# Modulation columns summed by VectorE under the first feed forward, reciprocals spread by GpSimd and one transpose, decays of the scan moved ahead of the latent attention

## The chip, the core and the metric

One core of a Trainium2 chip runs the whole program. The metric is the device time of one execution in microseconds (us). The engines run side by side, each its own instruction stream in order, and meet at semaphores: PE (TensorE, matrix products; PEld is its weight load), DVE (VectorE), ACT (ScalarE), POOL (GpSimd), and SP (SyncE), which issues the transfers of weights.

## What is computed

Two transformer blocks, one behind the other, in float32. The first (two layers) is a differential attention with a block-sparse attention and a gated convolutional feed forward. The second has two layers over a context and a latent stream of 256 tokens each. Every layer of it is modulated: six vectors per stream come from a product of a condition vector with a wide matrix, and scale, shift and gate the norms.

```python
for i in range(DEPTH):                                  # second block, DEPTH = 2
    ml = jnp.split(s_lat @ w_ada[i] + b_ada[i], 6, axis=-1)
    mc = jnp.split(s_ctx @ w_ada[i] + b_ada[i], 6, axis=-1)
    u_lat = modulate(h_lat, g_pre_mix[i], ml[0], ml[1])
    u_ctx = modulate(h_ctx, g_pre_mix[i], mc[0], mc[1])
    # layer 0: RWKV scan and window attention; layer 1: neighbourhood and global attention
    o_lat, o_ctx = mixer(u_ctx, u_lat, ...)
    h_lat = h_lat + ml[2] * rms_norm_2(o_lat, g_post_mix[i])
    f_lat = sqrelu_mlp(modulate(h_lat, g_pre_ff[i], ml[3], ml[4]), w_ff1[i], w_ff2[i])
    h_lat = h_lat + ml[5] * rms_norm_2(f_lat, g_post_ff[i])
    if i < DEPTH - 1:                                   # the context ends after layer 0's feed forward
        h_ctx = h_ctx + mc[2] * rms_norm_2(o_ctx, g_post_mix[i])
        f_ctx = sqrelu_mlp(modulate(h_ctx, g_pre_ff[i], mc[3], mc[4]), w_ff1[i], w_ff2[i])
        h_ctx = h_ctx + mc[5] * rms_norm_2(f_ctx, g_post_ff[i])
return h_lat
```

Of layer 1 the shift, the scale and the gate of the feed forward and the gate of the mixer are used for the latent stream alone; the context needs only shift and scale of the mixer. With 512 columns in a block, the modulation of a layer has 12 blocks.

## The kernel before

**Weights.** All weights come through a ring of four raw slots of 1 MB (128 partitions by 2048 floats). `chunks` lists the pieces in the order of use, and SP loads piece g when `release[g - 4]` has happened. To reach float32 precision with fast products a piece is split: ScalarE writes its rounded high part into one of three high slots (L377), VectorE subtracts it from the raw slot so that the low part remains (L388), and TensorE makes three products of each pair (L404 to L406). Pieces in the set `whole` are not split. `ahead_act(act, g)` and `ahead_dve(dve, g)` split every piece up to list index g; the stages call them with the index of the piece in hand plus `HIGH` = 3, between their own instructions, so these calls set where in the streams of ScalarE and VectorE a split stands. `parts` on TensorE waits for the split.

**Modulation.** Blocks 16 to 23 of the modulation (of layer 1: all but the mixer's shift and scale) are made under the two B attentions. `plan_ada` puts 16 whole pieces into the list. In each of the 16 attention units `ada_pe` multiplies half a block for four quarters of the rows at once (L1254); every second unit ScalarE copies the row out (`ada_act`, L1261), TensorE turns it into a column and sums the quarters (`ada_turn`, L1268), and VectorE adds the bias (`ada_dve`, L1274).

**Attention.** `Attention` runs over units of 128 queries of two heads; `tensor`, `vector` and `scalar` are its streams on the three engines. Per unit: scores on TensorE (L864), maximum on VectorE (L943 in the latent attention attBl, L948 and L952 in the context attention attBc), exponential on ScalarE (L1049), reciprocal of the sum on VectorE (L963), turn of the probabilities on TensorE (L876), a copy on ScalarE (L1064), values (L899). In "featured" units the values come out with features on the partitions, so the reciprocals must lie along the free axis: TensorE spreads them with two products of a broadcast reciprocal with the identity (L903), VectorE copies that out of PSUM and multiplies (L1003, L1007). 48 units are featured: eight in each layer of the first block, and all eight of attBl, attBc, attC and attD.

**Under the attentions.** Hooks put the preparation of the scan beside the units: in attBl `decays_dve` at units 0 and 1 (L1999 to L2005), `kd_dve` from unit 2 (L2014, L2015); in attBc products of keys and rates on GpSimd (L2081) and turns on TensorE (L2039, L2046). Ahead of attBl stands the projection projB, where VectorE makes running sums (L1915).

**Feed forward of layer 0.** It runs in eight eighths: ff1_e has two pieces (two tiles of hidden features each), ff2_e has two. TensorE goes ff1_0, ff1_1, ff2_0, ff1_2, ff2_1, ... , ff1_7, ff2_6, ff2_7. ff1_0 is made by stream: context tiles first, with the turns of the latent norm (L633) between them. Ahead of it is the output projection with `mix0.vector`; behind it, `add_last` and the projection proj1_k of layer 1, also by stream, with `keep_busy` fillers (L793) while the latent norm is made (VectorE L623, L669, L681).

## Time and profile before

| what | value |
|---|---|
| median of three runs | 1936.65 us (1934.16 to 1938.49) |
| the profiled execution | 1936.78 us, of it the span from first to last instruction 1934.9 us |
| mean granted TensorE clock | 0.995 of full speed |
| busy PE, PEld | 1869.8 us (97%), 1559.3 us (81%) |
| busy DVE, ACT, POOL | 1105.8 us (57%), 861.6 us (45%), 211.9 us (11%) |
| stage attBl, from 833.95 to 874.93 | 40.98 us |
| stage attBc, from 874.93 to 912.30 | 37.37 us |

A time line row gives start, length, engine, line, operation, output and input with their sizes, and in brackets how long the engine had been idle ahead of it and what ended that. Idle time of an engine that is not the last one in its stage costs nothing.

### The profile page before, as it was taken

What the parts mean: (1) busy time and instruction counts of PE and PEld (TensorE: products, weight loads), DVE (VectorE), ACT (ScalarE), POOL (GpSimd) and SP (SyncE); (2) the same over time, 40 slices, a digit from 0 to 9 for tenths busy, and PEclk for the clock granted to TensorE, in tenths of its full rate; (3) what the DMA queues carried; (4) which work ended last, traced back from release to release, by engine and by line L of the source; (5) the groups of instructions that cost most, each with busy time, mean ns of one, the idle gap of its engine ahead of it and who ended that gap; (6) DMA issues with size and microseconds to landing.
All of it is one profiled execution on the core that took longest, in us unless ns stands there. A gap on an engine that the chain in (4) does not pass through costs nothing. (4 is left out here: it accounts for less than half of the span.)

```text
span 1934.9 us, 37112 instructions
## 1 busy us (share of the span) xinstructions
PE 1869.8 (97%) x15824; PEld 1559.3 (81%) x15824; DVE 1105.8 (57%) x1835; ACT 861.6 (45%) x1559; POOL 211.9 (11%) x249
## 2 busy tenths in 40 slices
PE   7999999999999999999999999999999999899998
PEld 5768998776899788756898888888887798579986
DVE  6566774566667554476557665444444565546643
ACT  5465653446656542465322335322222254655532
POOL 2101221110122100103122211000000011000000
PEclk9999999999999999999999999999999999899999
DMA  7777665467766541353000042333332234024653
GB/s 267 250 256 224 189 183 175 166 227 263 223 166 195 175 142 55 115 174 110 26 4 4 4 151 65 104 119 98 100 107 88 66 99 139 25 88 133 194 180 124
DMA packets 219354, 264.68 MB, mean 137 GB/s; under 512 B 14214, under 2 KB 153782, under 8 KB 214711
## 3 DMA queue, kind: packets, MB, share of 16 engines
q1 hardware_dynamic: 218603, 261.49, 42.4%
q8 instruction: 126, 2.06, 0.4%
q10 hardware_dynamic: 588, 0.82, 0.1%
q14 instruction: 37, 0.30, 0.0%
HBM read 261.20 MB, written 1.09 MB: 136 GB/s over the span
## 5 line engine op out<-in xcount | busy, mean ns | idle before, releaser
L404 PE MATMUL acc<-rounded,rounded 128*128 128x512 f32 (+1 forms) x2552 | 875.1, 343 | 9.6 <-DVE rounded L684 4.1
L405 PE MATMUL acc<-rounded,rounded 128*128 128x512 f32 (+1 forms) x2552 | 867.0, 340 | 0.0
L406 PE MATMUL acc<-rounded,rounded 128*128 128x512 f32 (+1 forms) x2552 | 866.8, 340 | 0.0
L388 DVE TENSOR_TENSOR rounded<-arena,rounded 128x2048 fp32r<-128x2048 f32 (+1 forms) x194 | 434.3, 2241 | 285.9 <-ACT rounded L377 285.8
L404 PEld LDWEIGHTS acc<-rounded,rounded 128*128 128x128 f32 x2552 | 480.6, 188 | 80.1 <-issue 14.7
L405 PEld LDWEIGHTS acc<-rounded,rounded 128*128 128x128 f32 x2552 | 480.7, 188 | 60.0 <-issue 1.9
L406 PEld LDWEIGHTS acc<-rounded,rounded 128*128 128x128 f32 x2552 | 480.5, 188 | 60.0
L377 ACT ACTIVATE rounded<-arena 128x2048 fp32r<-128x2048 f32 (+1 forms) x194 | 362.9, 1873 | 341.6 <-PE acc L406 296.4
L1624 DVE SCALAR_TENSOR_TENSOR arena<-acc,pcol,arena 128x254 f32<-128x254 f32 (+1 forms) x176 | 76.8, 478 | 52.3 <-ACT arena L1605 50.8
L2200 PE MATMUL sc<-arena 64*64 64x64 f32 x2560 | 94.7, 221 | 8.8 <-DVE arena L2350 7.7
L2764 ACT ACTIVATE arena<-acc 128x512 f32<-128x512 f32 (+1 forms) x64 | 31.4, 490 | 159.6 <-PE acc L406 159.6
L2200 PEld LDWEIGHTS sc<-arena 64*64 64x64 f32 x2560 | 85.0, 134 | 16.5 <-DVE arena L2350 8.9
L2200 PE MATMUL acc<-arena 64*64 64x64 f32 (+1 forms) x2496 | 91.7, 229 | 2.6 <-issue 1.0
L2200 PEld LDWEIGHTS acc<-arena 64*64 64x64 f32 x2496 | 88.0, 134 | 5.4 <-issue 3.5
L2778 DVE TENSOR_TENSOR arena<-arena 128x512 f32<-128x512 f32 (+1 forms) x64 | 35.6, 557 | 99.1 <-ACT arena L2764 99.1
L1605 ACT ACTIVATE arena<-acc,pcol 128x256 f32<-128x256 f32 x88 | 44.9, 561 | 105.9 <-PE acc L406 105.9
L2603 POOL TENSOR_TENSOR stat<-stat,half 128x1 f32<-128x1 f32 x12 | 8.1, 679 | 688.2 <-DVE stat L2742 688.1
L1049 ACT ACTIVATE arena<-acc,stat 128x256 f32<-128x256 f32 (+2 forms) x128 | 66.1, 523 | 31.3 <-DVE stat L943 20.1
L864 PE MATMUL acc<-arena 64*128 64x256 f32 (+2 forms) x256 | 57.4, 504 | 6.2 <-ACT arena L1049 5.7
L2669 DVE TENSOR_TENSOR arena<-arena,acc 128x512 f32<-128x512 f32 x48 | 32.4, 684 | 51.1 <-PE acc L406 51.1
L1638 POOL TENSOR_TENSOR arena<-arena 128x256 f32<-128x256 f32 x44 | 36.1, 821 | 214.6 <-ACT arena L1609 214.6
L864 PEld LDWEIGHTS acc<-arena 64*128 64x128 f32 x256 | 22.6, 193 | 40.1 <-issue 24.9
(265 smaller groups left out, 1691.6 us busy)
## 6 DMA issues: line engine op xcount, KB each, us to landing
arena<-in_w_ff SPq DMA_DIRECT2D x64, 1024.0 KB, 5.4
arena<-in_w_ada SPq DMA_DIRECT2D x48, 1024.0 KB, 5.1
arena<-in_w_up SPq DMA_DIRECT2D x88, 512.0 KB, 5.1
arena<-in_w_in SPq DMA_DIRECT2D x24, 1024.0 KB, 5.3
arena<-in_w_down SPq DMA_DIRECT2D x20, 1024.0 KB, 5.0
arena<-in_w_out SPq DMA_DIRECT2D x16, 1024.0 KB, 5.1
arena<-in_w_in_even SPq DMA_DIRECT2D x9, 1024.0 KB, 5.3
arena<-in_w_in_odd SPq DMA_DIRECT2D x8, 1024.0 KB, 5.2
```

The lines of the kernel that those rows point to most:

```text
L377: act.activation(r32(high_slot(c)[:, 0:size(c)]), raw_slot(c)[:, 0:size(c)], ACT.Copy).then_inc(high_made, 1)
L388: dve.tensor_tensor(r32(w), w, r32(high_slot(c)[:, 0:size(c)]), ALU.subtract).then_inc(split_made, 1)
L404: pe.matmul(ps, ah, bh, start=first, stop=False)
L405: pe.matmul(ps, ah, bl, start=False, stop=False)
L406: return pe.matmul(ps, al, bh, start=False, stop=last)
L864: pe.matmul(ps[:, 0:self.width(u)], self.q(u, m), self.k(u, m), start=True, stop=True).then_inc(acc_full, 1)
L1049: act.activation(self.prob[:, u % 2, m, 0:w], bank("acc", f)[:, 0:w], ACT.Exp, bias=self.neg_max[:, 2 * u + m:2 * u + m + 1], scale=-1.0 i ...
L1605: act.activation(conv[:, i % 2, s, :], ps[:, s * SEQ:(s + 1) * SEQ], ACT.Identity, bias=col("conv_b", l * 2 * FT + s * FT + i), scale=conv ...
L1624: ins = dve.scalar_tensor_tensor(c, ps[:, s * SEQ:(s + 1) * SEQ - back], conv_col(l, j, i, s), c, ALU.mult, ALU.add)
L1638: pool.tensor_tensor(gT[1][:, i, :], act_g[:, i % 2, :], conv[:, i % 2, 1, :], ALU.mult).then_inc(g_full, 1)
L2200: ins = pe.matmul(out[h], lhsT[h], rhs[h], start=start, stop=stop)
L2778: dve.tensor_tensor(lo, lo, lo, ALU.mult).then_inc(hid_squared, 1)
```

## The change

It has three parts.

1. **The modulation of blocks 16 to 23 leaves the attentions.** `plan_late` puts one whole piece ahead of each ff1_e and each ff2_e, 16 in all. VectorE's `late_dve` takes the 128x512 quarters of a late piece, multiplies each by a scalar per partition (the latent condition alone) and adds them up, eight steps per block in a chain; it does so directly ahead of the split of the piece two places behind the late one. TensorE's `late_pe` sums over the partitions with a column of ones, once per block, inside the next ff1 (for the last block inside the last round); `late_add` adds the bias. The gains and gates are made in two places instead of one, and the gates of layer 1 are turned between proj1_k and the rest of that projection.
2. **The spread of the reciprocals** is made by GpSimd, which copies each pair out to 128x128 (`widen`), and by one transpose on TensorE. In attBc GpSimd's eight products are put between the widenings.
3. **`decays_dve`** is called behind the running sums of projB, and `kd_dve` begins at unit 0 of attBl.

```diff
+        def plan_late():
+
+            n = len(late_chunk)
+            view = I["w_ada_2"][1].rearrange("(k p) n -> p k n", p=P)
+            c, k0 = 512 * (4 + n // 2), 4 * (n % 2)
+            late_chunk.append(len(chunks))
+            whole.add(len(chunks))
+            chunks.append(view[:, k0:k0 + 4, c:c + 512])
+            release.append((late_read, n + 1))
+            if n % 2:
+                stage(("late", n // 2), tr=1)
...
                 c = split_chunks[n]
+                late_dve(dve, c)
                 dve.wait_ge(high_made, n + 1)
...
-        stage("attBl", acc=16, tr=16 + 4, sc=8 + 4)
-        plan_ada(range(16, 20), lambda n: sc_at["attBl"] + 3 * n)
-        stage("attBc", acc=16, tr=8 + 4 + 8, sc=8 + 4)
-        plan_ada(range(20, 24), lambda n: sc_at["attBc"] + 3 * n)
+        stage("attBl", acc=16, tr=16, sc=8)
+        stage("attBc", acc=16, tr=8 + 8, sc=8)
...
         def plan_ff1(e):
+            plan_late()
             stage(("ff1", e), acc=ET)
...
         def plan_ff2(e):
+            plan_late()
             stage(("ff2", e), acc=8)
...
-                pe.wait_ge(att_comb, self.base + u + 1)
-                for m in range(2):
-                    ins = pe.matmul(ps[m * HD:(m + 1) * HD, P:2 * P], self.recip[:, 2 * u + m:2 * u + m + 1].broadcast_to([P, HD]), ident,
-                                    start=True, stop=True, tile_position=(0, m * HD))
+                i = self.featured.index(u)
+                pe.wait_ge(att_wide, self.spread_units + i + 1)
+                ins = pe.transpose(ps[:, P:2 * P], self.wide[:, i % 2, :], ident)
...
+            def widen(self, pool, before=None):
+
+                for i, u in enumerate(self.featured):
+                    if before and u in before:
+                        before[u]()
+                    pool.wait_ge(att_comb, self.base + u + 1)
+                    if i >= 2:
+                        pool.wait_ge(att_spread, self.spread_units + i - 1)
+                    pool.tensor_copy(self.wide[:, i % 2, :].rearrange("p (m e) -> p m e", m=2),
+                                     self.recip[:, 2 * u:2 * u + 2].unsqueeze(2).broadcast_to([P, 2, HD])).then_inc(att_wide, 1)
...
+        def late_dve(dve, c):
+
+            while late_done[0] < len(late_chunk) and late_chunk[late_done[0]] + 2 <= c:
...
+                for k in range(4):
+                    s = silu_c[:, 4 * (n % 2) + k, 0:1]
+                    if n % 2 == 0 and k == 0:
+                        ins = dve.tensor_scalar(late_sum, w[:, k, :], s, None, ALU.mult)
+                    else:
+                        ins = dve.scalar_tensor_tensor(late_sum, w[:, k, :], s, late_sum, ALU.mult, ALU.add)
+                    if k < 3:
+                        link(dve, ins)
+                ins.then_inc(late_read, 1)
+
+        def late_pe(pe, b):
+
+            pe.wait_ge(late_read, 2 * b + 2)
+            ps = claim(pe, "tr", tr_at[("late", b)])
             for n in range(4):
-                ins = pe.matmul(ps[:, 2 * n:2 * n + 2], mod_row[:, n * P:(n + 1) * P], const("quarter_sum"), start=True, stop=True)
+                ins = pe.matmul(ps[:, 2 * n:2 * n + 2], late_sum[:, n * P:(n + 1) * P], ones[:, 0:2], start=True, stop=True)
             ins.then_inc(tr_full, 1)
...
+            for d in range(2):
+                decays_dve(dve, d)
             for tt in range(TT):
                 wait_drained(dve, "acc", acc_at["projB"] + 4 + tt)
...
             def hook(u):
-                if u < 2:
-                    decays_dve(dve, u)
-                else:
-                    kd_dve(dve, *divmod(u - 2, 4))
+                if u < 8:
+                    kd_dve(dve, *divmod(u, 4))
...
+            att.widen(pool, {1: key_rates((0, 0)), 2: key_rates((0, 1)), 3: key_rates((0, 2)), 4: key_rates((0, 3), (1, 0)),
+                             5: key_rates((1, 1), (1, 2)), 6: key_rates((1, 3))})
```

The lines are renumbered in the changed kernel: L388 is L390, L681 is L684, L2748 is L2777, L623 is L626, L864 is L859, L899 is L894, L876 is L871.

VectorE at the start of the feed forward, from the last step of the latent norm on (`rounded_66` to `rounded_69` are the raw slots). Before:

```order
L681 TENSOR_TENSOR rounded_54<-arena,rounded_52 128x4x128 [waits sc_drained0,norm_high_set]
L388 TENSOR_TENSOR rounded_67<-arena,rounded_64 128x2048 [waits high_made]
L2778 TENSOR_TENSOR arena<-arena 128x512 [waits acc_drained3]
L2778 TENSOR_TENSOR arena<-arena 128x512 [waits acc_drained0]
L2782 TENSOR_TENSOR rounded_57<-arena,rounded_55 128x512 [waits hid_high]
L388 TENSOR_TENSOR rounded_68<-arena,rounded_65 128x2048 [waits high_made]
```

and now:

```order
L684 TENSOR_TENSOR rounded_54<-arena,rounded_52 128x4x128 [waits sc_drained0,norm_high_set]
L1254 TENSOR_SCALAR arena<-arena,silu_c 128x512 [waits weights_landed0]
L1256 SCALAR_TENSOR_TENSOR arena<-arena,silu_c 128x512 [waits dve_chain] x3
L390 TENSOR_TENSOR rounded_67<-arena,rounded_63 128x2048 [waits high_made]
L2807 TENSOR_TENSOR arena<-arena 128x512 [waits acc_drained3]
L2807 TENSOR_TENSOR arena<-arena 128x512 [waits acc_drained0]
L2811 TENSOR_TENSOR rounded_57<-arena,rounded_55 128x512 [waits hid_high]
L390 TENSOR_TENSOR rounded_69<-arena,rounded_64 128x2048 [waits high_made]
```

The split that stands behind the norm was that of the first piece of ff1_1 and is now, behind four late steps, that of the second piece of ff1_0.

VectorE at the end of the feed forward, from the second but last update of the latent stream to its norm. Before:

```order
L2748 SCALAR_TENSOR_TENSOR h_lat<-arena,stat,h_lat 128x1024 [waits post_rstd,post_gated]
L2742 SCALAR_TENSOR_TENSOR stat<-stat 128x1 [waits post_squared]
L2709 TENSOR_TENSOR arena<-arena 128x512
L2748 SCALAR_TENSOR_TENSOR h_lat<-arena,stat,h_lat 128x1024 [waits post_rstd,post_gated]
L388 TENSOR_TENSOR rounded_66<-arena,rounded_65 128x2048 [waits high_made]
L623 TENSOR_SCALAR arena<-h_lat,stat 128x1024 [waits norm_rstd,tr_full,h_updated]
```

and now:

```order
L2777 SCALAR_TENSOR_TENSOR h_lat<-arena,stat,h_lat 128x1024 [waits post_rstd,post_gated]
L2771 SCALAR_TENSOR_TENSOR stat<-stat 128x1 [waits post_squared]
L2738 TENSOR_TENSOR arena<-arena 128x512
L2777 SCALAR_TENSOR_TENSOR h_lat<-arena,stat,h_lat 128x1024 [waits post_rstd,post_gated]
L390 TENSOR_TENSOR rounded_69<-arena,rounded_64 128x2048 [waits high_made]
L390 TENSOR_TENSOR rounded_66<-arena,rounded_65 128x2048 [waits high_made]
L626 TENSOR_SCALAR arena<-h_lat,stat 128x1024 [waits norm_rstd,tr_full,h_updated]
```

Both pieces of proj1_k are split here now; the first of them was split in the round before.

TensorE in two units of attBl, from values to values. Before:

```order
L899 MATMUL sc<-arena 64x128 [waits sc_drained1,tr_drained0,tr_drained1]
L899 MATMUL sc<-arena 64x128 x7
L903 MATMUL sc<-keep,stat 64x128 [waits att_comb]
L903 MATMUL sc<-keep,stat 64x128
L1268 MATMUL tr<-keep,arena 128x2 [waits tr_drained1,sc_drained1]
L1268 MATMUL tr<-keep,arena 128x2 x3
L876 MATMUL tr<-keep,arena 128x128 [waits tr_drained0,acc_drained0,acc_drained3]
L876 MATMUL tr<-keep,arena 128x128 x3
L876 MATMUL tr<-keep,arena 128x128 [waits tr_drained1]
L876 MATMUL tr<-keep,arena 128x128 x3
L1254 MATMUL sc<-arena,silu_c 32x512 [waits weights_landed3]
L1254 MATMUL sc<-arena,silu_c 32x512 x3
```

and now:

```order
L894 MATMUL sc<-arena 64x128 [waits sc_drained0,tr_drained0,tr_drained1]
L894 MATMUL sc<-arena 64x128 x7
L898 MATMUL sc<-keep,pcol 128x128 [waits att_wide]
L871 MATMUL tr<-keep,arena 128x128 [waits tr_drained1,acc_drained0,acc_drained3]
L871 MATMUL tr<-keep,arena 128x128 x3
L871 MATMUL tr<-keep,arena 128x128 [waits tr_drained0]
L871 MATMUL tr<-keep,arena 128x128 x3
L859 MATMUL acc<-arena 128x512 [waits acc_drained1]
L859 MATMUL acc<-arena 128x512 [waits acc_drained2]
```

The products of the modulation and their turns are gone, and one transpose, which waits for GpSimd, stands where two products waited for VectorE.

## Rows read from the trace of the kernel before

**Rows 1.** The page's first part: busy time, share of the span, instructions.

```profile
PE 1869.8 (97%) x15824; PEld 1559.3 (81%) x15824; DVE 1105.8 (57%) x1835; ACT 861.6 (45%) x1559; POOL 211.9 (11%) x249
```

**Rows 2.** Windows: stretch, length, busy PE, PEld, DVE, ACT, POOL, granted clock, DMA.

```profile
833.95:874.93 40.98, 38.49 (x348) 22.79 (x344) 33.61 (x92) 25.79 (x69) 0.00 (x0) 1.00 0.63 206
874.93:912.30 37.37, 35.79 (x403) 22.24 (x401) 20.15 (x66) 20.73 (x70) 10.19 (x9) 0.95 0.35 114
...
1193.83:1535.40 341.57, 341.57 (x1528) 276.28 (x1527) 156.82 (x166) 96.70 (x104) 0.00 (x0) 1.00 0.33 99
...
1645.00:1651.80 6.80, 6.07 (x16) 2.32 (x16) 3.08 (x6) 2.10 (x6) 0.00 (x0) 0.50 0.45 154
```

**Rows 3.** Time line (start, length) of PE in attBl.

```profile
848.82 1.05 PE L1268 MATMUL tr<-keep,arena 128*128 128x2 f32 x8
849.73 1.07 PE L876 MATMUL tr<-keep,arena 128*128 128x128 f32 x8
850.73 1.07 PE L1254 MATMUL sc<-arena,silu_c 128*32 128x512 f32 x8
...
853.71 0.39 PE L903 MATMUL sc<-keep,stat 128*64 128x128 f32 x4
854.03 1.09 PE L876 MATMUL tr<-keep,arena 128*128 128x128 f32 x8
```

**Rows 4.** Time line of attBl: one unit of DVE, and the spread that follows.

```profile
843.18 0.75 DVE L943 CUSTOM_DVE_ANT_0 acc<-acc,keep,neg_sink 128x512 f32<-128x512 f32 x1
...
844.72 0.17 DVE L963 RECIPROCAL stat<-stat 128x2 f32<-128x2 f32 x1
...
846.03 0.75 DVE L2015 SCALAR_TENSOR_TENSOR arena<-arena,pcol 128x512 f32<-128x512 f32 x1
...
846.70 0.75 DVE L943 CUSTOM_DVE_ANT_1 acc<-acc,keep,neg_sink 128x512 f32<-128x512 f32 x1
...
848.47 0.42 PE L903 MATMUL sc<-keep,stat 128*64 128x128 f32 x4
```

**Rows 5.** Time line of DVE: behind the running sums, and in the decays.

```profile
826.37 0.69 DVE L1802 TENSOR_TENSOR arena<-arena,keep 128x512 f32<-128x512 f32 x1 [10.97 <-ACT arena L1879]
...
835.53 2.29 DVE L2000 TENSOR_TENSOR arena<-arena,stat 128x2048 f32<-128x2048 f32 x1
```

**Rows 6.** Time line of DVE and POOL in attBc.

```profile
877.83 0.16 DVE L952 TENSOR_TENSOR stat<-stat,neg_sink 128x2 f32<-128x2 f32 x1
...
886.66 1.26 POOL L2081 TENSOR_TENSOR arena<-arena 128x512 f32<-128x512 f32 x1 [3.46 <-DVE arena L2072]
...
887.28 0.66 DVE L952 TENSOR_TENSOR stat<-stat,neg_sink 128x2 f32<-128x2 f32 x1
```

**Rows 7.** Time line of PE in attC; a line of POOL's table.

```profile
1664.06 1.09 PE L876 MATMUL tr<-keep,arena 128*128 128x128 f32 x8
...
1667.38 1.09 PE L876 MATMUL tr<-keep,arena 128*128 128x128 f32 x8
...
L2174 POOL COPY arena<-keep 128x256 f32<-128x256 f32 x16 | 7.9, 497 | 50.3 <-PE acc L2200 50.0
```

**Rows 8.** Time line of PE and DVE at the start of the feed forward.

```profile
1193.83 0.36 PE L404 MATMUL acc<-rounded,rounded 128*128 128x256 f32 x1
...
1194.96 2.50 DVE L681 TENSOR_TENSOR rounded<-arena,rounded 128x512 fp32r<-128x512 f32 x4
1198.49 2.29 DVE L388 TENSOR_TENSOR rounded<-arena,rounded 128x2048 fp32r<-128x2048 f32 x1 [1.03 <-ACT rounded L377]
```

**Rows 9.** Time line of PE and DVE at the end of the feed forward.

```profile
1556.71 0.36 PE L404 MATMUL acc<-rounded,rounded 128*128 128x256 f32 x1 [1.07 <-DVE rounded L681]
...
1562.64 2.29 DVE L388 TENSOR_TENSOR rounded<-arena,rounded 128x2048 fp32r<-128x2048 f32 x1
...
1566.30 1.09 PE L633 MATMUL tr<-keep,arena 128*128 128x128 f32 x8 [1.08 <-DVE arena L623]
```

**Rows 10.** Time line of PE in layer 1's projection, behind a wait.

```profile
1644.96 2.37 PE L2950 MATMUL tr<-keep,arena 128*128 128x128 f32 x8 [2.19 <-ACT arena L2991]
```

More of the change, by code:

```diff
@@ L313, in plan_up @@
                 release.append((acc_full, acc_at[key] + i + 1))
[L315 to L327 removed]
+        late_read = sem("late_read")
+        late_chunk = []
+        def plan_late():
[8 more added lines that the diff above has]
+                stage(("late", n // 2), tr=1)
         def is_up(g):
@@ L511, in first_and_second_block @@
         plan_norm(("mix", 1, 0))
+        stage("late_gates", tr=1)
         stage("proj1", acc=4 + 4 + 4 + 2 + 4, tr=6)
@@ L774, in feat_gemm_by_stream, with feat_gemm @@
                         ins.then_inc(acc_full, 1)
-        def feat_gemm(pe, key, f, n, rhs, start=0):
+        def feat_gemm(pe, key, f, n, rhs, start=0, late=None):
             for i in range(start, n):
+                if i == 2 and late is not None:
+                    late_pe(pe, late)
                 if i % 2 == 0:
@@ L1732, in first_and_second_block @@
         at_ff0_end = r4.at
+        late_sum = Region(at_ff0_end + 9 * SEQ).take(512)
         r4 = Region(at1)
@@ L2224, in step_pe @@
             if s == 1:
-                pe.wait_ge(mod_ready, 2 * DEPTH)
-                pe.transpose(claim(pe, "tr", tr_at["gates"])[0:mod_gates.shape[1], 0:P], mod_gates, ident).then_inc(tr_full, 1)
+                pe.wait_ge(mod_ready, 2)
+                pe.transpose(claim(pe, "tr", tr_at["gates"])[0:2 * KT * 2, 0:P], gates_of[0], ident).then_inc(tr_full, 1)
             for d, i in TURNS[:2]:
@@ L2818, in ff0_tensor @@
                 elif e < EIGHTHS:
-                    feat_gemm(pe, ("ff1", e), acc_at[("ff1", e)], ET, lambda kt: both(uT, lambda v: v[:, kt, :]))
+                    feat_gemm(pe, ("ff1", e), acc_at[("ff1", e)], ET, lambda kt: both(uT, lambda v: v[:, kt, :]), late=e - 1)
                 if e:
@@ L2877, in first_and_second_block @@
         spread2 = Region(at_y2).take(2, P)
+        wide2 = Region(at_y2 + 2 * P).take(2, P)
         yT2 = uT1
@@ L3142, in _ @@
                     wait_drained(sp, "tr", tr_at["gates"])
-                    for post in posts.values():
-                        post.gate_out(sp)
+                    mix0.gate_out(sp)
+                    ff0.gate_out(sp)
                 if g == chunk_at["out2_0"] + 1:
```

179 lines of the change are left out of this document (86 added, 93 removed).

## The prediction

> **What bounds the kernel now.** I read the page's busy table first, then a table of windows by stage, then the time lines of the places that the diff touches. TensorE is busy 97% of the span [rows 1], and in the feed forward of layer 0 it has no idle at all: 341.57 us busy of 341.57 [rows 2]. So there is no slack there: work added to TensorE's stream adds its whole length, and a hole in it adds the hole. The two B attentions are where work is taken away, and there too TensorE is the last: it is busy 38.49 of 40.98 us in the latent one and 35.79 of 37.37 us in the context one, with VectorE at 33.61 and 20.15 [rows 2]. The question is therefore what comes next in the attentions when TensorE gets less to do, and what the added work does to a feed forward that had no gap.
>
> **Latent attention (attBl).** A unit costs TensorE 4.30 us from one turn to the next (849.73 to 854.03), and 0.91 us more in every second unit for the turn of a modulation block [rows 3]: 4.76 on average, eight units 38.1 of the 40.98 us, and 2.9 us of start and end. The change takes out the half block (1.0 of its 1.07 busy), the turn (0.46 per unit) and most of the spread (0.32 from start to start becomes one transpose; eight transposes take 1.0 [rows 3], so 0.13, a saving of 0.19). That leaves 3.1 us. VectorE's unit takes 3.52 us when nothing holds it up, from the maximum at 843.18 to the next at 846.70, without an idle stretch [rows 4]; it keeps all of that work. So VectorE ends last: I take 3.6 us per unit, a tenth for hand-overs. Eight units are 28.8; start and end I put at 4.2, since the last unit's chain from VectorE over ScalarE to TensorE now stands open at the end. That is 33.0, **8.0 us less**, between 6 (3.85 us a unit) and 9.
>
> The decays are two chains of some 3.1 us, of which one instruction is 2.29 [rows 5]. They go to a place where VectorE waits 10.97 us for ScalarE [rows 5]; 6.2 us fit, so they cost nothing there. Were that cover gone they would cost 6.2 us. Leaving attBl they are part of the 8.0.
>
> **Context attention (attBc).** TensorE loses eight halves (8.0), four turns (3.6) and 1.5 of spreads: 13.1 of 35.79 us. VectorE and ScalarE are both busy under 21 us there [rows 2], so neither is a bound; what may hold is the chain maximum, exponential, turn, values within a unit, and GpSimd, which now widens the reciprocals between its eight products. A product takes 1.26 us [rows 6]; at the fifth and sixth unit two of them and a widening stand ahead of a transpose on TensorE. If TensorE stays nearly full the stage falls by 13; if the chain takes 3.6 us a unit, as in attBl, it is 28.8 and the gain 8.5. I take **11.0 us less**.
>
> **The other spreads.** 32 more units have the same edit. In the last attentions TensorE runs at 3.32 us a unit with no wait (1664.06 to 1667.38) [rows 7]; 0.19 times 32 is 6.1. GpSimd's widening of 128x128 I bound by 0.25 and 0.50 us, half and the whole of its 128x256 copy at 497 ns [rows 7]; a reciprocal stands some 3.6 us ahead of the spread that reads it (844.72 against 848.47 [rows 4]), which hides either. For edges I take **5.5 us less**, between 4 and 6.
>
> **Work on TensorE in the feed forward.** The eight column sums come back there, each of the form of the old turn, 0.91 us (848.82 to 849.73) [rows 3]: **7.3 us more**, since nothing hides them. VectorE's 64 multiply-adds of 128x512 are some 0.7 us each (0.75 for a scaled add of this shape [rows 4]), about 45 us, beside 156.82 busy of 341.57 [rows 2]: hidden in the steady rounds, if the splits still come in time.
>
> **The lead of the splits.** ScalarE and VectorE split a chunk when the loop index plus three reaches it, and the index now counts late chunks, which are not split. In a steady round that shortens the lead from two chunks to one, some 11 us (48 products, of which 1528 fill the 341.57 us [rows 2]), which still covers a split and four late steps. At two ends it doesn't.
>
> At the start, the second chunk of the first eighth used to be split during the output projection. Now it is split after the latent norm and after four late steps, as the order of VectorE shows. TensorE asks for it at 1193.83 [rows 8]. VectorE ends the norm's last step at 1194.96 + 2.50 = 1197.46 [rows 8]; four steps of 0.7 bring 1200.25 and the split's 2.29 [rows 8] 1202.55 (ScalarE's half, which the split of 1198.49 waited 1.03 us for, is in time). TensorE stands **8.7 us**; if the late steps were free it would be 5.9.
>
> At the end, the first chunk of the next projection used to be split a round before. Now it is the one that was second: it is split at 1562.64 and is there at 1564.93 [rows 9], where TensorE began at 1556.71 [rows 9]. It stands 8.2 us. Before, it streamed and then filled time until 1.08 us ahead of the turn of the latent norm at 1566.30 [rows 9], 8.5 us in all; behind 1564.93 that ends at 1573.4, and the 1.08 us are gone. So **7.1 us more**; the second split behind it delays the latent norm by 2.3 us, under the stream.
>
> After a hole the clock falls. TensorE waited 2.19 us at 1642.8 [rows 10], and the stretch from 1645.0 to 1651.8 has a granted clock of 0.50, the 1.2 GHz level [rows 2]. By the Trainium skill (TensorE: Matmul & The Clock Gate, "Part 1: The HAM clock gate") the clock is gated by how busy TensorE has been; the trace agrees, with 0.50 behind that wait. Half speed for half of that stretch or the whole, 3.4 to 6.8 us, costs 1.7 to 3.4: **2.5 us** behind the first hole, **2.3** behind the second, which is partly filler. Small additions at the projection (a transpose, its copy, three gain steps) get 0.4.
>
> **Sum.** -8.0 - 11.0 - 5.5 + 7.3 + 8.7 + 2.5 + 7.1 + 2.3 + 0.4 = +3.8 us. The profiled execution took 1936.78 us (a span of 1934.9 and 1.9 around it), the median of the runs is 1936.65: 1940.6 us.
>
> **The rivals.** *The holes are shallow and the attentions give all* (faster). The clock stays up behind both holes (-4.8), attBc falls by 13 and attBl by 9 (-3): 1932.8; with a late step at 0.5 us in place of 0.7 and the whole 6.1 of the other spreads it is 1931.4. For it: waits of 1.07 us as at 1556.71 [rows 9] left no slow stretch. Against it: holes of eight us are longer than the 2.19 that did.
>
> *GpSimd gets in the way in the attentions* (slower). A two-input VectorE step of 128x2 that takes 0.16 us at 877.83 took 0.66 at 887.28 and ended just as GpSimd's product of 886.66 did (both at 887.9) [rows 6]. In attBl VectorE is the new bound and each unit now has a widening beside it. At 0.5 us a unit in both attentions the gain falls by 8, and two late widenings in attBc add 1.5: 1950. It decides from a VectorE unit of 4.1 us. By the Trainium skill (GPSIMD Engine Reference, "8. Key points") GpSimd shares its SBUF interfaces with VectorE, with contention for VectorE instructions that have two SBUF inputs; the row at 887.28 agrees. Against it: the widening is short, and follows the reciprocal at once, where VectorE reads PSUM.
>
> *A lead of one chunk is too short* (slower). If a late slot is read so late that its refill and the splits take over 11 us, each of some 14 later rounds stands 1 to 3 us: 1955 to 1980. Against it: a split takes 1.03 of waiting and 2.29 [rows 8] and the four late steps 2.8, so a refill has some 5 us of the 11 to itself.
>
> That the change takes no modulation work from the B attentions is not a case: the order shows TensorE without it.
>
> **How the numbers follow.** The forecast, both holes and the gains as summed, gets 0.50, with 1934 to 1947; the faster rival 0.24, 1926 to 1934; GpSimd in the way 0.17, 1947 to 1954; the short lead 0.09, 1955 to 1980. Leaving out the last and the outer part of the two others gives 1928 to 1951. About 0.2% (3.9 us) is what a measurement can tell from no change: 1932.8 to 1940.5 is the same. The forecast lies on its upper edge, so its half is shared: 0.03 faster, 0.24 same, 0.23 slower. With the rivals: faster 0.25, same 0.26, slower 0.49.
>
> **What would show it.** TensorE should wait some 8 us on VectorE's split just after the second turn of the latent norm in the first feed forward, and some 8 us at the first multiply of the following projection, each followed by a stretch at 0.50. In attBl the maxima should come every 3.6 us with VectorE busy nearly throughout; attBc should take some 26 us. In the rest of the feed forward TensorE should have no wait over 0.3 us, and eight groups of 0.9 us. The prediction is wrong if the holes are under 5 us, if a hole recurs in each round, or if the B attentions give less than 12 us together.

## The result and the profile after

The changed kernel takes 1951.24 us (four executions, 1946.78 to 1953.72), the kernel before in the same session 1937.18 us. The ratio is 1.0072, with a 95% interval of 1.005 to 1.0094: slower, by 14.1 us where 3.8 were forecast, and 0.24 us outside the range. The profiled execution is the fastest of the four: 1946.78 us, a span of 1945.0, 10.0 us over the profiled execution of before. So the forecast misses the profiled execution by 6.2 us, and the other executions lie 4 to 7 us higher still.

TensorE is busy 15 us less than in [rows 1], and is done 10 us later:

```profile
PE 1854.7 (95%) x15553; PEld 1557.4 (80%) x15553; DVE 1149.7 (59%) x1899; ACT 856.7 (44%) x1552; POOL 228.0 (12%) x297
```

Where the time went is read by laying the same TensorE instruction of both traces side by side. Starts in us (where the row says end, the end), worked out from the two traces; the shifts are taken before rounding:

| instruction of TensorE | before | after | shift |
|---|---|---|---|
| first scores of attBl | 832.64 | 831.57 | -1.07 |
| first scores of attBc | 874.93 | 867.53 | -7.41 |
| first product of the scan | 914.77 | 895.98 | -18.79 |
| end of the scan | 1127.27 | 1111.79 | -15.48 |
| turns of the latent norm, first feed forward | 1179.68 | 1164.52 | -15.16 |
| first product of the near bias | 1457.34 | 1458.86 | +1.52 |
| end of the last one | 1539.90 | 1544.41 | +4.51 |
| end of the last turn under proj1_k | 1571.11 | 1583.89 | +12.78 |
| first scores of attC | 1647.85 | 1660.74 | +12.89 |
| turns of the last norm | 1740.57 | 1750.61 | +10.04 |

The B attentions and the first block give 18.8 us, the scan takes 3.3 back, the start of the feed forward 11.4, its eighths 8.3, the start of proj1_k 8.3, and the last attentions give 2.9; the remaining 0.4 us are small shifts between these places.

**The two holes** are where the forecast has them. The time lines of TensorE and of VectorE at the start of the feed forward (start, length, engine, line; L406 is the first multiply, L684 the norm's last step, L1254 and L1256 the late steps, L390 the split; it answers to [rows 8]):

```profile
1177.87 1.04 PE L636 MATMUL sc<-keep,arena 128*128 128x128 f32 x8
1187.31 0.58 PE L406 MATMUL acc<-rounded,rounded 128*128 128x256 f32 x1 [8.40 <-DVE rounded L390]
```
```profile
1179.80 2.50 DVE L684 TENSOR_TENSOR rounded<-arena,rounded 128x512 fp32r<-128x512 f32 x4
1182.21 0.48 DVE L1254 TENSOR_SCALAR arena<-arena,silu_c 128x512 f32<-128x512 f32 x1
1182.73 2.33 DVE L1256 SCALAR_TENSOR_TENSOR arena<-arena,silu_c 128x512 f32<-128x512 f32 x3
1184.97 2.29 DVE L390 TENSOR_TENSOR rounded<-arena,rounded 128x2048 fp32r<-128x2048 f32 x1
```

And at the start of proj1_k, where [rows 9] show the stream of before:

```profile
1569.45 0.58 PE L406 MATMUL acc<-rounded,rounded 128*128 128x256 f32 x1 [9.30 <-DVE rounded L390]
```

Windows of after (stretch, length, busy PE, PEld, DVE, ACT, POOL, granted clock, DMA share, GB/s): the latent attention with its start, the context attention, and the ten microseconds about each hole. Within both holes and behind them the clock is at 0.51, the 1.2 GHz level:

```profile
828.12:867.53 39.41, 30.54 (x245) 19.70 (x245) 31.53 (x86) 25.96 (x69) 2.73 (x8) 1.00 0.00 1
867.53:893.32 25.79, 23.32 (x281) 16.93 (x281) 19.43 (x60) 17.17 (x61) 12.22 (x16) 1.00 0.01 2
...
1183.20:1193.60 10.40, 6.29 (x29) 6.29 (x30) 3.99 (x4) 0.09 (x1) 0.00 (x0) 0.51 0.34 101
...
1562.10:1572.50 10.40, 3.05 (x14) 3.05 (x15) 8.82 (x10) 6.40 (x8) 6.37 (x6) 0.51 0.27 92
```

### The profile page after: what moved, and what is told of

It reads as the page before. It is cut to its first block and busy times, and to the rows that moved or that the text cites. A ratio compares the mean times of both kernels' runs of the same rounds, so it can differ in the third digit from the quotient of the medians.

```text
span 1945.0 us, 36712 instructions
## 1 busy us (share of the span) xinstructions
PE 1854.7 (95%) x15553; PEld 1557.4 (80%) x15553; DVE 1149.7 (59%) x1899; ACT 856.7 (44%) x1552; POOL 228.0 (12%) x297
## 5 line engine op out<-in xcount | busy, mean ns | idle before, releaser
L406 PE MATMUL acc<-rounded,rounded 128*128 128x512 f32 (+1 forms) x2552 | 877.4, 344 | 26.2 <-DVE rounded L390 18.9
L390 DVE TENSOR_TENSOR rounded<-arena,rounded 128x2048 fp32r<-128x2048 f32 (+1 forms) x194 | 434.0, 2241 | 263.1 <-ACT rounded L378 263.0
L406 PEld LDWEIGHTS acc<-rounded,rounded 128*128 128x128 f32 x2552 | 482.7, 189 | 96.3 <-DVE rounded L390 20.8
L2226 PE MATMUL sc<-arena 64*64 64x64 f32 x2560 | 95.7, 224 | 10.2 <-DVE arena L2376 8.0
L2226 PEld LDWEIGHTS sc<-arena 64*64 64x64 f32 x2560 | 86.3, 136 | 17.7 <-DVE arena L2376 9.3
L859 PE MATMUL acc<-arena 64*128 64x256 f32 (+2 forms) x256 | 58.6, 492 | 7.3 <-ACT arena L1046 6.8
L894 PEld LDWEIGHTS sc<-arena 128*64 128x64 f32 x544 | 29.2, 136 | 33.0 <-ACT arena L1061 32.1
```

Source lines behind the costliest of these rows:

```text
L390: dve.tensor_tensor(r32(w), w, r32(high_slot(c)[:, 0:size(c)]), ALU.subtract).then_inc(split_made, 1)
L406: pe.matmul(ps, ah, bh, start=first, stop=False)
L859: pe.matmul(ps[:, 0:self.width(u)], self.q(u, m), self.k(u, m), start=True, stop=True).then_inc(acc_full, 1)
L894: pe.matmul(ps[m * HD:(m + 1) * HD, 0:P], self.v(u, m, kb), self.probT[:, u % 2, (m * n + kb) * P:(m * n + kb + 1) * P], start=(kb == 0), ...
L2226: ins = pe.matmul(out[h], lhsT[h], rhs[h], start=start, stop=stop)
```

## The experiments

Each line is compared with executions of the kernel before on the same chip; the difference is that of the medians.

| run | what it is | median, us | to before, us | ratio, 95% interval |
|---|---|---|---|---|
| e1_early_b | after, second piece of ff1_0 split early | 1940.83 | +4.6 | 1.0011 to 1.0032 |
| e2_both_early | and the first piece of proj1_k too | 1932.77 | -3.4 | 0.9970 to 0.9988 |
| e3_filled | after, both holes overfilled | 1957.50 | +21.3 | 1.0092 to 1.0120 |
| e3b_filled | after, both holes filled | 1944.88 | +8.4 | 1.0028 to 1.0054 |
| e4_spread_pe | after, spreads back on TensorE | 1953.18 | +17.0 | 1.0071 to 1.0099 |
| e5_ada_alone | and the decays back in attBl: the groups alone | 1955.40 | +19.0 | 1.0081 to 1.0109 |
| e6_attn_filled | e2 with fillers in the B attentions | 1929.40 | -7.1 | 0.9947 to 0.9972 |
| e7_only_decays | before, with the decays moved | 1931.37 | -5.1 | 0.9960 to 0.9981 |
| e8_all_filled | e3b with e6's fillers | 1944.65 | +7.9 | 1.0025 to 1.0050 |
| e9_only_spread | before, with the spreads on GpSimd | 1934.15 | -2.6 | 0.9973 to 0.9993 |
| e10_pow_late | e6, GpSimd's power behind a widening | 1930.77 | -6.0 | 0.9949 to 0.9978 |
| e11_decays_spread | before, with both small parts | 1928.52 | -5.7 | 0.9959 to 0.9983 |

**The holes.** Two runs split the pieces in question earlier. With the first of them the first late piece is also read one split later, behind the norm; nothing else of the change is touched.

```diff
 e1: in mix0's latent norm                  # and ahead_act(...) on ScalarE
+    ahead_dve(dve, chunk_at[("ff1", 0)] + 1)
     norm_scale(dve, latent, 1)
...
 e1: also in late_dve                       # and a call of it behind mix0.vector
-            while late_done[0] < len(late_chunk) and late_chunk[late_done[0]] + 2 <= c:
+            while late_done[0] < len(late_chunk) and late_chunk[late_done[0]] + (2 if late_done[0] else 3) <= c:
...
 e2: also in add_last, between its steps    # and ahead_act(...) at n == 1 on ScalarE
+    if n == 2:
+        ahead_dve(dve, chunk_at[key] + HIGH - 1)
```

> The changed kernel, but the second piece of ff1_0 is split while the latent norm waits (ScalarE before its last square of the latent stream, VectorE before the second scaling), and the first late piece is read behind the norm. Theory (a hole in TensorE's stream costs its length and the half-speed stretch behind it): the hole of 8.40 us and the 3.1 us that a slow stretch of 10.2 us costs behind it go, so 1951.2 - 11.5 = about 1940, and in the profile no wait over 1 us behind the second turn of the latent norm. Rival (the hole only moves work that is given back later, or the time is lost in the attentions): 1948 to 1952.

> As e1, and the first piece of proj1_k is split inside the last round of the feed forward (ScalarE behind its second square, VectorE behind its third tile). Theory: the second hole of 9.30 us and 1.5 us of slow clock go as well, less up to 2.3 us since VectorE's split now stands in the chain of the context norm: 6 to 9 us under e1, so 1931 to 1934, ahead of the kernel before (1937.2). Rival (the holes are not what costs): within 3 us of e1.

Measured: 1940.83 and 1932.77 us, both as the theory has it. The first hole is gone, as TensorE's row there in the second run says (it answers to the 8.40 above), and in the first run the other hole stands unchanged:

```profile
1174.86 0.36 PE L406 MATMUL acc<-rounded,rounded 128*128 128x256 f32 x1 [1.07 <-DVE rounded L684]
```
```profile
1562.32 0.58 PE L406 MATMUL acc<-rounded,rounded 128*128 128x256 f32 x1 [9.32 <-DVE rounded L390]
```

Where these two pieces are split decides whether the change is slower or faster: 17.5 us against before (+14.1 to -3.4). The list of TensorE's waits in e2 from 1170 to 1580 us (what waited, on what: total, times, longest) shows what is left at these places, waits on the norm and a last one on a split:

```profile
PE tr L636 <- DVE arena L626: 2.6, 2, 1.5
PE acc L406 <- DVE rounded L684: 2.6, 2, 1.5
PE acc L406 <- DVE rounded L390: 1.1, 1, 1.1
```

**The clock behind the holes.** Here the holes stay and TensorE is kept busy in them by products of no use.

```diff
     # feat_gemm_by_stream, before the multiplies that wait
+    if s and key == ("ff1", 0) and i == 2:
+        keep_busy(pe, "acc", f + i, 18)      # 34 in e3
+    if s and key == "proj1_k" and i == 0:
+        keep_busy(pe, "acc", f + i, 20)      # 38 in e3
```

> The changed kernel with fillers on TensorE in both holes (34 and 38 products of 256 columns that nothing reads), so that the holes stay as long as they are. Theory on the clock (TensorE's idle time brings the slow stretches): no stretch at 0.50 at the two places, 4.6 us less by the profile, so 1946 to 1947, and less still, 1942 to 1945, if the 4.5 us by which the timed runs lie over the profiled one are slow stretches of the same two places. Rival (the clock falls for another reason, or the fillers cost what they save): 1950 to 1952.

Measured: 1957.50 us, above both cases, since a filler is two records of 0.218 us and not one, and the fillers outlast the holes. The row of the first hole, 14.84 us long where the hole was 8.40, says nothing on the clock's price:

```profile
1179.09 14.84 PE L802 MATMUL acc<-keep 128*128 128x256 f32 x68
```

> The changed kernel with matrix products of no use put into TensorE's two new holes, this time sized by the length of one filler as the first such run showed it (two records, 0.436 us together): 18 of them (7.85 us) at the start of the first feed forward, 20 (8.7 us) at the start of proj1_k, against holes of 8.40 and 9.30 us. Theory (the holes cost their length and, behind each, a stretch of 10.2 us at half speed that costs 2.3 to 3.0 us): the holes keep their length within 1 us, the two half-speed stretches behind them are gone, and the time is 4 to 6 us below the changed kernel's 1951, so 1945 to 1947. Rival (the half-speed stretches come anyway, or move to where other work then waits): 1950 to 1952, with the same share of half-speed time in the trace. The fillers' results go nowhere; nothing of the computation changes.

Measured: 1944.88 us, 0.1 under the theory's range. The fillers leave idle of 0.63 us in the first hole and 0.66 in the second, and the windows behind both holes stand at 1.00, where those of after had 0.72 and 0.83:

```profile
1188.00:1198.00 10.00, 10.00 (x86) 10.00 (x86) 0.69 (x1) 0.64 (x2) 0.00 (x0) 1.00 0.09 32
...
1569.00:1579.00 10.00, 10.00 (x78) 9.64 (x77) 2.86 (x8) 2.71 (x7) 0.57 (x1) 1.00 0.01 2
```
```profile
1188.00:1198.00 10.00, 10.00 (x66) 10.00 (x66) 0.00 (x0) 0.00 (x0) 0.00 (x0) 0.72 0.20 68
...
1569.00:1579.00 10.00, 9.55 (x60) 9.27 (x61) 4.10 (x4) 0.00 (x0) 4.08 (x4) 0.83 0.01 2
```

TensorE does 86 instructions in the first window where it did 66. So filling the two holes gives 5.6 us (+14.1 to +8.4, each against its own before; the medians differ by 6.4; the two intervals, 9.7 to 18.2 and 5.4 to 10.5 us, just overlap). Of this the trace of after can hold at most 4.6 us at the two places, an estimate: 6.2 us of the first half-speed stretch and 3.0 of the second lie behind the end of the idle, and half speed costs at most half of that. The larger part of the 17.5 us is thus the idle itself.

**The small parts.** One run takes the spreads out of the changed kernel, one the decays as well, and three put them into the kernel before alone and together.

```diff
 e4: values_by_feature                       # and no widening on GpSimd
-    ins = pe.transpose(ps[:, P:2 * P], self.wide[:, i % 2, :], ident)
+    for m in range(2):
+        ins = pe.matmul(ps[m * HD:(m + 1) * HD, P:2 * P], self.recip[...].broadcast_to([P, HD]), ident, ...)
 e5: e4, and under_latent_dve                # decays_dve no longer behind the running sums
-    if u < 8:
-        kd_dve(dve, *divmod(u, 4))
+    if u < 2:
+        decays_dve(dve, u)
+    else:
+        kd_dve(dve, *divmod(u - 2, 4))
 e7: before, with the reverse of e5's edit to the decays
 e9: before, with the reverse of e4's edit
 e11: before, with both
```

> The changed kernel with the reciprocals spread by two products on TensorE again, and nothing widened by GpSimd. Theory (the spreads give little: 1.1 us in the first block, 2.7 in the last attentions by the shift of the two traces, 1 to 2 in the B attentions): 4 to 6 us slower, 1955 to 1957. Rival (GpSimd is in the way in the attentions and takes back what TensorE saves): 1948 to 1952.

> The kernel before with one part of the change alone: GpSimd widens the reciprocals and TensorE transposes them, in all 48 units; modulation groups and decays stay in the B attentions. The prediction's price was 0.19 us for a unit, 8.5 us for the 48 (of them 3.0 in the B attentions). The trace of the changed kernel shows 3.22 us a unit in the last attentions where there were 3.32, so 0.10. Theory (0.10 a unit, less the 0.66 us wait in each first attention): 3 to 4 us below before, 1932.5 to 1934. Rival 1 (the prediction's 0.19): 1928 to 1929.5. Rival 2 (GpSimd takes it back): 1935.5 to 1939.

Measured: 1953.18 us, 2.9 us more than the whole change against before, with intervals that overlap, and 1934.15 us, 2.6 less than before. The first lies between its two cases. The second has an interval of 1.4 to 5.2 us, which holds the 3 to 4 of 0.10 us a unit (the median lies 0.15 us above that case's times) and excludes the 8.5 that the expectation works out from the prediction's 0.19. The prediction's sum itself holds 5.5 us for 32 of the 48 units, and that lies outside as well. The rows of one unit of attC in the changed kernel (values L894, spread L898, turn L871, scores L859), and the same in the kernel before, a unit behind [rows 7]:

```profile
1675.85 1.09 PE L894 MATMUL sc<-arena 128*64 128x128 f32 x16
1676.87 0.33 PE L898 MATMUL sc<-keep,arena 128*128 128x128 f32 x1
1677.04 1.04 PE L871 MATMUL tr<-keep,arena 128*128 128x128 f32 x8
1678.01 1.13 PE L859 MATMUL acc<-arena 64*128 64x512 f32 x4
1679.06 1.09 PE L894 MATMUL sc<-arena 128*64 128x128 f32 x16
```
```profile
1669.46 1.09 PE L899 MATMUL sc<-arena 128*64 128x128 f32 x16
1670.39 0.39 PE L903 MATMUL sc<-keep,stat 128*64 128x128 f32 x4
1670.71 1.09 PE L876 MATMUL tr<-keep,arena 128*128 128x128 f32 x8
```

The spread's own place shrinks from 0.32 (1670.39 to 1670.71) to 0.17 us, where 0.13 were forecast. But the one wide product starts 1.02 us after the values' start where the narrow ones did at 0.93: here a 128x128 product behind 128x64 ones comes 0.09 us later than a 128x64 one. The turn, which was the first of that width before, takes 0.97 us to the scores where it took 1.02 (1664.06 in [rows 7] to 1665.08). A unit takes 3.21 us (1675.85 to 1679.06) for 3.32.

> The kernel before with the last part of the change alone: the decays centred behind their running sums, not in the latent attention; the modulation groups stay in the B attentions and the spreads on TensorE. Theory (each decay of 2.9 us in the latent attention's first units lies on a VectorE that TensorE waits for only in part, and behind the running sums it is hidden under projections): 0 to 3 us below before, so 1933.5 to 1936.5. Rival (behind the running sums it delays what VectorE does for the projections): 1938 to 1942.

Measured: 1931.37 us, 5.1 less than before, more than either case. VectorE's maxima in the trace of e7 come 2.74 and 3.00 us apart in the first units (834.64, 837.38, 840.38), where the first two of before are 4.43 and 4.80 apart (833.95, 838.38, 843.18):

```profile
834.64 0.76 DVE L943 CUSTOM_DVE_ANT_0 acc<-acc,keep,neg_sink 128x512 f32<-128x512 f32 x1 [1.67 <-PE acc L864]
...
837.38 0.75 DVE L943 CUSTOM_DVE_ANT_1 acc<-acc,keep,neg_sink 128x512 f32<-128x512 f32 x1
```

In these two traces the latent attention is 2.1 us shorter and the context attention 2.8, of which up to 1.7 are a half-speed stretch that before has there (880.43 to 883.84) and e7 has not. How much of the 5.1 us is the decays' own work is therefore open.

> Only the first part of the change: the eight modulation groups under the feed forward as in the changed kernel, but the spreads on TensorE and the decays of the scan in the latent attention, both as before. It differs from the run with the spreads back on TensorE (1953.2) by the decays alone. Theory (the latent attention's units are bounded by VectorE and by the turn of the weights, so the decays in it cost a part of their 2 x 2.9 us): 1955 to 1959. Rival (the decays cost nothing where they stood): 1952 to 1954.

> The kernel before with the two small parts of the change together and without the large one: decays behind their running sums and spreads widened by GpSimd, the modulation groups still in the B attentions. Alone the decays measured 5.1 us and the spreads 2.6 us below before. Theory (the two add up, since one frees VectorE at the start of the latent attention and the other TensorE in every unit): 1928 to 1930, below every variant that moves the groups. Rival (they pay for the same wait, as the decays did beside the moved groups, where they gave 2.2): 1931 to 1933.

Measured: 1955.40 us, at the lower end of the theory: 2.0 us more than e4 (+19.0 to +17.0). But the intervals of the two overlap, and its trace has 57.0 us at half speed where that of e4 has 50.3, so that the decays cost this beside the moved groups is not shown. And 1928.52 us, 5.7 below its own before, where the two alone add up to 7.7; the interval (3.3 to 7.9) holds the 5.1 of the decays alone and the 7.7, and does not tell whether the two add up. In time it is the fastest of all, by its ratio level with e6 and e7; so far as these runs tell, the two small parts without the large one are as good as the repaired whole.

**The clock in the B attentions.** The trace of e2 has 6.8 us at half speed in the latent attention, where the traces of before and after have none, and 3.4 in the context one, where before has as much and after has none. The windows of e2, and the same of e6, which fills TensorE's waits there:

```profile
838.40:845.20 6.80, 6.80 (x29) 3.57 (x28) 3.97 (x14) 4.60 (x14) 0.96 (x2) 0.50 0.00 1
875.90:879.30 3.40, 3.40 (x19) 2.09 (x18) 2.20 (x6) 1.17 (x6) 1.41 (x2) 0.50 0.00 0
```
```profile
838.40:845.20 6.80, 6.54 (x55) 3.94 (x54) 5.57 (x15) 5.05 (x16) 0.69 (x2) 1.00 0.00 1
875.90:879.30 3.40, 3.24 (x25) 2.15 (x24) 3.05 (x9) 2.53 (x12) 1.56 (x2) 1.00 0.01 2
```

```diff
 e6: e2, and in Attention.tensor and values
+    if u == 0 and self.key in ("attBl", "attBc"):
+        keep_busy(pe, "tr", self.tr[0][0], 3 if self.key == "attBl" else 2)
+    if self.key == "attBl" and u >= 5:
+        keep_busy(pe, *self.values_at(u), {5: 2, 6: 4, 7: 1}[u])
 e8: e3b with the same lines
```

> The run with both splits early (1932.8) and, besides, fillers of 0.436 us in TensorE's waits in the two B attentions (three before the first transposition and two, four and one before the values of units 5, 6 and 7 of the latent attention, two at the start of the other). Theory (the half-speed stretches of 3.4 and 6.8 us, which the traces of the changed kernel's variants show in or behind these attentions, come of TensorE's waits there and cost 1 to 3 us): no half-speed stretch between 830 and 910 us and 1929.5 to 1931.5. Rival (they come with the load before, or the fillers run over the waits): 1932.5 to 1936. The fillers' results go nowhere.

> The changed kernel with both sets of fillers: 18 and 20 in the two holes, as in the run that measured 1944.9, and those in the waits of the two B attentions that brought the variant with early splits from 1932.8 to 1929.4. What is left over the kernel before is then the change's instructions and holes without any loss to the clock. Theory (two separate losses to the clock, 6.4 us behind the holes and 3.4 us in the B attentions): 1940.5 to 1942.5. Rival (the fillers in the attentions gained by something that only the early splits leave room for, or the losses overlap): 1944 to 1946. The fillers' results go nowhere.

Measured: 1929.40 us, 3.6 us better than e2, each against its own before, and 0.1 under the theory's range; but 1944.65 us in the other pair, 0.5 better than e3b, as the rival has it. The traces fit both. From the first scores of attBl to the first product of the scan e2 takes 67.7 us and e6 64.4; e3b takes 64.4 and e8 64.6, for e3b has no half-speed stretch there that fillers could remove.

Up to the scan, e1, e2, e3 and e3b have the instructions of the changed kernel, so five traces show the same work. It takes 64.4 us in after and in e3b and 64.7 in e3, with at most 0.7 us at half speed; it takes 68.9 in e1 and 67.7 in e2, with 13.7 and 10.2 us at half speed. So the clock cost the B attentions 3.3 to 4.5 us in two of five traced executions. How often it does so in the other executions of the changed kernel is not shown.

> The run with early splits and fillers in the B attentions (1929.4), with one step moved: in the two first attentions GpSimd widens the reciprocals of unit 13 before it takes the power for the sub-norm, where the changed kernel does it after. Theory (the waits of 0.66 us before a spread at unit 13 of each of the two are due to that order, and lie on the path): both waits gone and 0.8 to 1.3 us less, 1928.1 to 1928.6. Rival (the power then comes late for VectorE's scaling, which TensorE waits for at the end of the attention): no gain, 1929 to 1931.

```diff
 e10: e6, and in pool_att1
-    att[("att1", l)].widen(pool, {13: lambda: subnorm_pool(pool, l)})
+    att[("att1", l)].widen(pool, {14: lambda: subnorm_pool(pool, l)})
```

Measured: 1930.77 us, no gain, and the wait is still there, so the theory fell. The row of TensorE in the first attention of e10:

```profile
128.72 0.44 PE L896 MATMUL sc<-arena 128*64 128x128 f32 x4 [0.66 <-DVE arena L1010]
```

It is VectorE's multiply by the spread that releases it (L1010), and who delays that was not pursued.

## Why the prediction was wrong, point by point

The direction was right and its mechanism was the one forecast. Without the two holes the change is 3.4 us faster than before (e2), with them 14.1 slower. What failed are four steps of the sum. A spread was priced at 0.19 us and gave 0.10 to 0.11 a unit. The latent attention's unit was put at 3.6 us, with a VectorE that hardly waits, and took 3.86, with a wait in every second unit. The scan was put at nothing and took 3.3 us back. And the clock outside the holes was put at nothing, while the median lies 4.5 us over the profiled execution; by the estimate under "The other executions" that is more time at half speed.

Of the 6.2 us by which the profiled execution misses the sum, the first block has 1.7, the latent attention 1.7, the scan 3.3 and the eighths 1.0 too much; proj1_k came out 1.1 cheaper, and the rest about cancels. In that rest the context attention and the last attentions came out near their forecast by luck, since half-speed stretches of before fall into both.

**The holes** were right. The first was forecast as 8.7 us and is 8.40; the late steps, 4 times 0.7, take 2.76 (1182.21 to 1184.97), and the split's end is off by 0.1. The half-speed stretch behind it costs 3.0 us for 2.5. The split of proj1_k was forecast for 1564.93 on the old scale; TensorE starts at 1569.45, which is 1564.94 without the shift of 4.51. That place costs 8.3 us where 7.1 and 2.3 were forecast.

**The column sums** were right: eight of 0.87 to 0.88 us each, 7.0 for 7.3. But one wait of 0.95 us was not in the working, which allowed 0.3. In the eighth where the near bias is made, VectorE has a late addition, four late steps and a split in a row ahead of the step that frees TensorE's bank, and TensorE's time line answers with the wait; the place costs some 1.3 us:

```profile
1467.28 1.12 PE L2952 MATMUL sc<-arena,keep 128*128 128x512 f32 x2 [0.95 <-DVE arena L2963]
```

The prediction had set VectorE's 45 us beside its idle half and looked at the splits alone, not at the other steps queued behind them.

**The spreads** are the term that failed most clearly: 0.19 us for each of 48 units, of which the sum holds 5.5 us for 32 as a term of its own and 1.5 of TensorE's time within each B attention. All 48 gave 2.6 us alone, and 2.9 in the change with intervals that overlap. The prediction took the spread's own interval for its cost and left out that the new form starts later behind the values. In the first block a gain of 2.75 became 1.07, and in the last attentions the 2.85 us hold some 1.7 of clock: before has 10.2 us at half speed there, after 6.8, so the spreads' part is some 1.1, an estimate.

**The latent attention** gave 6.3 us, not 8.0, at the lower end of the 6 to 9. A unit takes 3.54 and 4.18 us in turn (maxima at 851.05, 854.59 and 858.77), 3.86 on average where 3.6 were taken; the lower end was 3.85. In the shorter unit VectorE works without a break, as forecast. In the longer one it waits 0.55 us for TensorE's spread, which stands behind the values of that unit, and these start at 855.46, right behind ScalarE's copy of the turn, which ends at 855.36. So the bound there is a chain through three engines, and not VectorE alone. GpSimd's widening does not make it: with the spreads on TensorE (e4) the units are 3.54 and 4.13 us, with a wait of 0.50. The rows of after and of e4:

```profile
856.85 0.29 DVE L1002 COPY arena<-sc 128x128 f32<-128x128 f32 x1 [0.55 <-PE sc L898]
```
```profile
857.69 0.29 DVE L998 COPY arena<-sc 128x128 f32<-128x128 f32 x1 [0.50 <-PE sc L898]
```

In the last units TensorE itself waits for these copies. Its list of waits in after from 832 to 894 us, over both B attentions, has 4.8 us of them, and 4.1 of these are in the latent one.

```profile
PE sc L894 <- ACT arena L1061: 4.8, 7, 1.9
```

**The context attention** gave 11.4 us for 11.0, but up to 1.7 of it is a half-speed stretch (880.43 to 883.84 in before) that after has at 903.40, in the scan; without it the gain is 9.7. The scan so took back 3.3 us, which no term of the sum held: that stretch, and some 1.6 us, of which TensorE's waits for its own instructions show 0.9 (1.9 us in after, 1.0 in before). Among the variants the scan's own loss, half-speed stretches taken off, lies between -0.2 and 2.3 us; what sets it stays open.

**The other executions.** Four of the 10.3 us between forecast and median are in no trace of the changed kernel: its executions without a trace lie at granted clocks of 0.986 to 0.988, the profiled one at 0.990, and each step of 0.001 goes with some 1.7 us (1945.0 to 1951.9 us of span for 0.990 to 0.986). A mean lower by 0.001 is 3.9 us more at half speed, which cost up to 1.9 us; by this estimate more half speed accounts for the difference. Where it lies is not shown, but traces of two variants at these clocks point to places: e4 (0.988) and e5 (0.986) have 50.3 and 57.0 us at half speed where after has 40.1, with 6.8 and 13.7 in and just ahead of the B attentions, where after has none, and 13.7 and 10.2 at attC, where after has 6.8. With the holes filled (e3b) the clock is 0.992 to 0.996, as before the change. A forecast made against one trace took the clock of that trace for the clock of all.

**The rivals.** GpSimd in the way was priced at 1950, and the time came out there, but not by it: it named a VectorE unit of 4.1 us in the latent attention, and there the units are 3.54 and 4.13 without GpSimd (e4) and 3.54 and 4.18 with it. Nor do the spreads on TensorE (e4) make the kernel faster. Its mechanism is real in attBc. VectorE's step of 128x2 with two inputs from SBUF beside a GpSimd product, and that product:

```profile
873.58 0.68 DVE L940 TENSOR_TENSOR stat<-stat,neg_sink 128x2 f32<-128x2 f32 x1
```
```profile
872.96 1.28 POOL L2102 TENSOR_TENSOR arena<-arena 128x512 f32<-128x512 f32 x1 [1.30 <-DVE arena L2090]
```

It ends with the product, at 874.3. Six of the eight steps are stretched so, to 0.67 to 1.19 us from 0.16, and the eight take 5.1 us where they took 3.4 in before; without widenings (e4) they take 4.6, so most of it is the products, which stood in this stage before. By the Trainium skill (GPSIMD Engine Reference, "8. Key points") GpSimd and VectorE share their interfaces to SBUF, with contention for VectorE instructions of two SBUF inputs; these rows agree. The widening takes 0.28 to 0.30 us in 45 of 48 cases, within the bounds of 0.25 and 0.50. In attBl VectorE's 128x2 steps stay at 0.15 to 0.17 us, but none of them runs beside a widening, so what a widening would do to one is not shown. The one widening that met a VectorE step of 128x512 with two inputs from SBUF (837.25 to 837.92) took longer itself:

```profile
837.40 0.67 POOL L992 COPY pcol<-stat 128x128 f32<-128x128 f32 x1 [37.62 <-DVE stat L951]
```

The short lead of one chunk left no hole in the steady rounds. The faster rival's time (1926 to 1934) is what e2 and e6 reach once the holes are gone, though not by its way, which had the B attentions give 22 us: they gave 17.7.

## What to carry to other kernels

When a list that is worked through with a fixed lead gets new entries, the lead in useful entries shrinks, and the price is paid where the engine that works ahead is also the one that is late; here splitting two pieces earlier gave back 17.5 us. A replaced instruction is priced over the whole unit, from the start of the instruction before it to that of the one behind, in both forms, not by its own interval. And a hole in TensorE's stream is priced with the half-speed stretch behind it, against several executions and not only the profiled one.

## What the runs showed of the hardware

- The stretch at half speed about an idle of 8 to 9 us lasts 10.24 us in the trace of after (1183.29 to 1193.53, 1562.17 to 1572.41), begins within the idle, and costs 3.0 us at the first place. Behind the same idle of 8.40 us the half speed went on for 6.2 us in after, 4.9 in e5 and 3.1 in e4. Other stretches are 3.41 and 6.83 us long, such as the 6.83 behind the 2.19 of [rows 10].
- Filling a hole with products of no use kept the clock at 1.00 behind it, and one filler takes 0.436 us. Filled to 0.63 us short of the hole's end this gave 5.6 us, of which the traces account for up to 4.6; 6 to 7 us too many in each of two holes cost more than the clock gave.
- The same instructions with the same waits of 1 to 2 us are followed by half speed in one execution and not in another. Five traces have the changed kernel's latent attention with a wait of 1.68 to 1.69 us at its start, where before waits 0.69: half speed follows in e1 and e2, and not in after, e3 and e3b. The rows of e2 and of after:

```profile
837.39 2.47 PE L859 MATMUL acc<-arena 64*128 64x512 f32 x4 [1.68 <-ACT arena L1046]
```
```profile
835.24 1.79 PE L859 MATMUL acc<-arena 64*128 64x512 f32 x4 [1.68 <-ACT arena L1046]
```

- A transposition of 128x128 in float32 takes 0.17 us of TensorE's stream here where four narrow products took 0.32, but it starts 0.09 us later behind products on 128x64 tiles than they did.
- A VectorE step of 128x2 with two SBUF inputs takes 0.16 us alone and 0.67 to 1.19 beside a GpSimd product of 128x512, at whose end it ends.
